# Eight-core diffusion block: four modulation-row chunks go from TensorE strips to VectorE sums, and eight from two stages into one

### What is the reference?

```python
mx = silu(c) @ w_mod + b_mod                      # 6 rows of 1024: the modulation
sh1, sc1, g1, sh2, sc2, g2 = split(mx, 6)
hx = modulate(rmsnorm(x, g_norm1), sh1, sc1)
hc = modulate(rmsnorm(ctx, g_norm1), csh1, csc1)
px = hx @ w_in                                    # q, k, v, Hyena, conformer, gates
...                                               # k, v of the context from hc; four mixers
x = x + g1 * (merged @ w_o)
x = x + g2 * swiglu(modulate(rmsnorm(x, g_norm2), sh2, sc2), w_ffn_in, w_ffn_out)
```

### What does the change do?

The second norm's eight `late` chunks all go into the projection stage, one behind each convolution from the second on and two behind the last. The first gate's four chunks become `late` 8 to 11, summed by VectorE behind the keys' norm, with one sum over partitions per half-row left to TensorE in heads 2 and 3. The second gate's chunks stay strips of TensorE in heads 4 to 7. The order of loads and the slots that join follow from that. `macc` becomes six tiles, at three addresses.

```diff
@@ -56,14 +56,13 @@
 
 
 CHUNKS = [("mod", j) for j in range(6)] + [("u", 0), ("mod", 6), ("mod", 7)]
-CHUNKS += [("u", 1), ("late", 0), ("u", 2), ("u", 3), ("late", 1)]
-CHUNKS += [("late", 2), ("kv", 0), ("kv", 1), ("late", 3), ("kv", 2), ("kv", 3)]
-CHUNKS += [("late", j) for j in range(4, 8)] + [("q", j) for j in range(2)] + [("own", j) for j in range(3 * NB)]
+CHUNKS += [("u", 1), ("late", 0), ("late", 1), ("u", 2), ("late", 2), ("u", 3)]
+CHUNKS += [("late", 3), ("late", 4), ("late", 5), ("kv", 0), ("late", 6), ("late", 7), ("kv", 1), ("kv", 2)]
+CHUNKS += [("late", 8), ("kv", 3)] + [("late", j) for j in range(9, 12)]
+CHUNKS += [("q", j) for j in range(2)] + [("own", j) for j in range(3 * NB)]
 for _h in range(HEADS):
     CHUNKS += [("gate", 2 * _h), ("gate", 2 * _h + 1)]
-    if _h == 1:
-        CHUNKS += [("row", 0), ("row", 1)]
-    if _h >= 2:
+    if _h >= 4:
         CHUNKS += [("row", _h)]
     if _h == 3:
         CHUNKS += [("branch", 0), ("branch", 1)]
@@ -84,8 +83,8 @@
 MOD_COLS = (D, D + HALF, 0, HALF)
 RAW_KB = (132, 140, 148, 80, 88, 68, 116, 124, 185, 20, 28, 177, 40, 48)
 SLOTS = 3
-JOINS = {("own", 2): 10, ("own", 3): 8, ("own", 8): 9, ("row", 0): 3, ("row", 1): 4, ("gate", 4): 12,
-         ("gate", 5): 13, ("gate", 10): 5, ("branch", 0): 11,
+JOINS = {("own", 2): 10, ("own", 3): 8, ("own", 8): 9, ("gate", 3): 3, ("gate", 4): 4, ("gate", 5): 12,
+         ("gate", 6): 13, ("gate", 10): 5, ("branch", 0): 11,
          ("branch", 6): 6, ("branch", 7): 7, ("wo", 0): 8, ("fi", 3): 9, ("fo", 0): 10}
 
 LEAVES = {("gate", 1): 8, ("gate", 2): 9, ("gate", 6): 10, ("gate", 8): 12, ("row", 4): 13, ("branch", 1): 11}
@@ -239,7 +238,7 @@
         o2 = at("o2", 185, [P, T])
         tap_t = at("tap_t", 189, [P, 4, DB])
         uo = at("uo", 112, [P, NB, P])
-        macc = at("macc", 193, [P, DB])
+        macc = [at(f"macc{g}", kb, [P, DB]) for g, kb in enumerate((193, 193, 193, 195, 193, 114))]
         dl = at("dl", 197, [P, DB])
 
         kraw = [at(f"kraw{t}", kb, [P, DB]) for t, kb in enumerate((185, 187, 189, 191, 195, 197, 162))]
@@ -512,13 +511,13 @@
                 elif CHUNKS[n] == ("own", 8):
 
                     sp.wait_ge(s_qtr, 1)
-                elif CHUNKS[n] == ("row", 0):
+                elif CHUNKS[n] == ("gate", 3):
 
                     sp.wait_ge(s_prod, NBLK)
                 elif CHUNKS[n] == ("branch", 0):
 
                     sp.wait_ge(s_utr, NBLK)
-                elif CHUNKS[n] == ("gate", 4):
+                elif CHUNKS[n] == ("gate", 5):
 
                     sp.wait_ge(s_hy, 1)
                 elif CHUNKS[n] == ("gate", 10):
@@ -733,7 +732,7 @@
                 pe.wait_ge(s_lacc, g + 1)
                 for i in range(4):
                     o = 5 * HALF + 2 * (4 * g + i)
-                    mm = mmul(ps[:, o:o + 2], macc[:, i * P:(i + 1) * P], ones[:, 0:2], start=True, stop=True)
+                    mm = mmul(ps[:, o:o + 2], macc[g][:, i * P:(i + 1) * P], ones[:, 0:2], start=True, stop=True)
                 mm.then_inc(s_lsum, 1)
 
             def mm3(o, a_hi, a_lo, b_hi, b_lo, start, stop):
@@ -783,6 +782,8 @@
                     kdft(7)
                     taps(4)
                     late_columns(0)
+                if s == 5:
+                    late_columns(1)
 
 
             def kv_tile(part, sub, i, t):
@@ -820,8 +821,8 @@
                                 mm = kv_tile(part, sub, i, t)
                     if sub < 3:
                         mm.then_inc(s_wused, 1)
-                    if part == 0 and sub == 1:
-                        late_columns(1)
+                    if part == 0 and sub < 2:
+                        late_columns(2 + sub)
 
 
             def group(o, x, kind, i, n, width=DB, start=True, stop=True, k0=0):
@@ -843,7 +844,6 @@
             own_x = ho[:, :, HALO:HALO + P]
 
 
-            late_columns(2)
             pe.wait_ge(s_kn, 1)
             for c in range(NB):
                 b = KT_BANK[c]
@@ -856,7 +856,6 @@
                 for t in range(KEYT):
                     mm = turn(ps[:, b * HALF + t * P:b * HALF + (t + 1) * P], kraw[t][:, c * P:(c + 1) * P])
                 mm.then_inc(s_ktr, 1)
-            late_columns(3)
 
             def q_turn():
                 pe.wait_ge(s_qn, 1)
@@ -952,17 +951,24 @@
 
                 g, kh = divmod(m, 2)
                 place = arrived(pe, "row", m)
-                if m == 0:
-                    pe.wait_ge(s_zhy, 1)
+                if m == 4:
                     pe.wait_ge(s_csl, 1)
-                if kh == 0 and g:
+                if kh == 0:
                     pe.wait_ge(s_rtaken, g)
                 strips(bank(7), place, kh).then_inc(s_used, 1)
 
             def gate_row_sum(g):
 
-                pe.wait_ge(s_rcp, g + 1)
-                mmul(bank(7), ones, lrow2[g % 2][:, :], start=True, stop=True).then_inc(s_rsum, 1)
+                if g == 0:
+                    pe.wait_ge(s_zhy, 1)
+                if g == 1:
+                    pe.wait_ge(s_rtaken, 1)
+                if g < 2:
+                    pe.wait_ge(s_lacc, 5 + g)
+                else:
+                    pe.wait_ge(s_rcp, g - 1)
+                part = macc[4 + g] if g < 2 else lrow2[g % 2]
+                mmul(bank(7), ones, part[:, :], start=True, stop=True).then_inc(s_rsum, 1)
 
             def inverse():
                 pe.wait_ge(s_hy, 1)
@@ -993,16 +999,14 @@
                 else:
                     pe.wait_ge(s_ownev, 3 * NB)
                 scores(h)
-                if h in (2, 4, 6):
-                    gate_row_sum(h // 2 - 1)
+                if h in ROW_SUM_AT:
+                    gate_row_sum(ROW_SUM_AT[h])
                 mm = group(bank(h % 2), own_x, "gate", 2 * h + 1, 4, start=False, k0=4)
                 mm.then_inc(s_used, 1)
                 turn_weights(h)
                 if h == 0:
                     inverse()
-                if h == 1:
-                    gate_strips(0)
-                if h:
+                if h >= 4:
                     gate_strips(h)
             values(HEADS - 1)
 
@@ -1123,8 +1127,6 @@
             def strips_out(g):
 
                 act.wait_ge(s_used, rank(WHERE["row", 2 * g + 1], read_by_pe))
-                if g >= 2:
-                    act.wait_ge(s_rsum, g - 1)
                 copy(lrow2[g % 2][:, :], bank(7)).then_inc(s_rcp, 1)
 
             def row_out(g):
@@ -1209,7 +1211,7 @@
             for t in range(KEYT):
                 act.wait_ge(s_kmm, t + 1)
                 if t == 0:
-                    act.wait_ge(s_lacc, 2)
+                    act.wait_ge(s_lsum, 4)
                     act.wait_ge(s_kfold, 1)
                 copy(kraw[t][:, :], bank(KV_BANK[t])).then_inc(s_kev, 1)
             act.wait_ge(s_kms, 1)
@@ -1224,8 +1226,6 @@
                     func(qsq[:, :], bank(4), ACT.Square).then_inc(s_qev, 1)
                 act.wait_ge(s_ktr, c + 1)
                 copy(kT[:, c, :], bank(KT_BANK[c], width=KEYS)).then_inc(s_kT, 1)
-            act.wait_ge(s_lsum, 4)
-            act.dma_start(xo_t[:, :], xown).then_inc(s_xown, 16)
             act.wait_ge(s_qms, 1)
             rsqrt(qr[:, 0, :], qr[:, 1, :], HD).then_inc(s_qrs, 1)
 
@@ -1272,10 +1272,14 @@
                 if h == 0:
                     act.wait_ge(s_utr, NBLK)
                     act.dma_start(modr[:, :, :], gbias).then_inc(s_gb, 16)
-                if h % 2:
+                if h in (5, 7):
                     strips_out(h // 2)
+                if h == 3:
+                    act.wait_ge(s_rsum, 1)
+                    act.dma_start(xo_t[:, :], xown).then_inc(s_xown, 16)
                 if h == 4:
                     act.wait_ge(s_lx, 1)
+                    act.wait_ge(s_rsum, 2)
                     func(lnq[:, :, :], cfo[:, :, :], ACT.Square).then_inc(s_lsq, 1)
                 if h == 5:
                     act.wait_ge(s_lv, 1)
@@ -1486,12 +1490,13 @@
                 ts(ho[:, :, 0:HALO], ho[:, :, 0:HALO], vcol("halo", 0), None, ALU.mult)
                 ts(ho[:, :, HALO + P:OWN], ho[:, :, HALO + P:OWN], vcol("halo", 1), None, ALU.mult).then_inc(s_ho, 1)
 
-            def late(m, acc):
+            def late(m):
 
                 g, kh = divmod(m, 2)
+                acc = macc[g]
                 place = arrived(dve, "late", m)
-                if kh == 0 and g:
-                    dve.wait_ge(s_lsum, g)
+                if kh == 0 and g in (1, 2, 4):
+                    dve.wait_ge(s_lsum, (0, 1, 2, 0, 3)[g])
                 for k in range(4):
                     wk, ck = place[:, k * DB:(k + 1) * DB], cs[:, 2 * (4 * kh + k):2 * (4 * kh + k) + 1]
                     if kh == 0 and k == 0:
@@ -1554,8 +1559,10 @@
                     dve.wait_ge(s_ch, 1)
                     tt(h_lo[:, :, T:TC], xr[:, :, T:TC], h_hi[:, :, T:TC].bitcast(F32),
                        ALU.subtract).then_inc(s_clo, 1)
-                if s in (1, 2, 4, 7):
-                    late((1, 2, 4, 7).index(s), macc)
+                if s:
```

(28 more changed lines are left out.)

### What does the profiler show before the change?

One profiled execution on the slowest core, in us unless ns is written; L12 is line 12 of the kernel. 1 busy time (PEld: TensorE's weight loads), 2 busy tenths in 40 slices (PEclk: granted clock), 3 DMA queues, 4 the chain that ended last, 5 costly groups with the idle time before them and its releaser, 6 DMA issues.

```text
span 567.7 us, 6508 instructions; the slowest of 8 cores (564.9 to 567.7 us)
## 1 busy us (share of the span) xinstructions
PE 543.4 (96%) x2498; PEld 387.0 (68%) x2498; DVE 405.1 (71%) x627; ACT 216.0 (38%) x255; POOL 90.3 (16%) x67
## 2 busy tenths in 40 slices
PE   2999999999999999989999999999999899999996
PEld 1334667778888888859888664555568657888885
DVE  3389667676759989343799889841229989988884
ACT  5657441210000020142211244434457568677762
POOL 0000043323425443000000100072090000000000
PEclk9999999999999999999999999999999999999999
DMA  8997912220620320679782799998779999999940
GB/s 224 340 323 256 273 70 75 74 75 0 202 72 24 148 75 7 215 214 311 284 305 83 207 325 342 341 331 268 264 249 292 350 339 346 345 345 325 344 163 37
DMA packets 21407, 125.80 MB, mean 222 GB/s; under 512 B 2176, under 2 KB 4352, under 8 KB 7680
## 3 DMA queue, kind: packets, MB, share of 16 engines
q1 hardware_dynamic: 19648, 120.62, 63.5%
q10 hardware_dynamic: 1728, 4.76, 2.9%
HBM read 124.85 MB, written 0.52 MB: 221 GB/s over the span
## 4 chain that ended last, share of the span: by engine, by line
PE 83%; DVE 8%; DMA 5%; ACT 2%; issue 1%; SPq 0%; DVEq 0%; ACTq 0%
PE ps L740 15%; PE ps L742 15%; PE ps L741 15%; PE ps L830 9%; PE ps L879 8%; DVE raw_lo L1754 4%; DMA raw<-in_w 4%; PE ps L611 2%; PE ps L633 2%; PE ps L641 2%; PE ps L921 2%; PE ps L947 2%; DMA dl<-in_deltas 1%; PE ps L691 1%; PE ps L897 1%; PE ps L898 1%
## 5 line engine op out<-in xcount | busy, mean ns | idle before, releaser
L1754 DVE TENSOR_TENSOR raw_lo<-raw,raw_hi 128x2048 fp32r<-128x2048 f32 x41 | 93.6, 2290 | 8.7 <-ACT raw_hi L1106 7.5
L1106 ACT ACTIVATE raw_hi<-raw 128x2048 fp32r<-128x2048 f32 x41 | 78.5, 1915 | 15.1 <-PE ps L742 14.2
L830 PE MATMUL ps<-raw,ho 128*128 128x512 f32 x144 | 66.0, 601 | 1.9 <-DMA raw<-in_w 1.9
L740 PE MATMUL ps<-h_hi,whi 128*128 128x512 f32 x128 | 52.4, 409 | 0.7 <-DVE h_lo L1426 0.5
L830 PEld LDWEIGHTS ps<-raw,ho 128*128 128x128 f32 x144 | 26.1, 190 | 37.7 <-issue 34.4
L742 PE MATMUL ps<-h_hi,wlo 128*128 128x512 f32 x128 | 50.0, 390 | 0.0
L741 PE MATMUL ps<-h_lo,whi 128*128 128x512 f32 x128 | 49.8, 389 | 0.0
L879 PEld LDWEIGHTS ps<-ho,raw 128*128 128x128 f32 x384 | 47.0, 190 | 3.8 <-issue 3.8
L879 PE MATMUL ps<-ho,raw 128*128 128x130 f32 (+1 forms) x384 | 47.5, 282 | 0.0
L740 PE MATMUL ps<-whi,h_hi 128*128 128x512 f32 x112 | 43.7, 390 | 0.0
L742 PE MATMUL ps<-whi,h_lo 128*128 128x512 f32 x112 | 43.6, 389 | 0.0
(11 more groups left out here) (254 smaller groups left out, 1001.4 us busy)
## 6 DMA issues: line engine op xcount, KB each, us to landing
raw<-in_w SPq DMA_DIRECT2D x98, 1024.0 KB, 12.1
mod_w<-in_w SPq DMA_DIRECT2D x8, 1024.0 KB, 19.9
xr<-in_xc SPq DMA_DIRECT2D x8, 512.0 KB, 12.2
a_b<-in_bias ACTq DMA_DIRECT2D x8, 320.0 KB, 10.1
raw<-in_w SPq DMA_DIRECT2D x2, 512.0 KB, 13.3
xr<-in_xc SPq DMA_DIRECT2D x1, 1024.0 KB, 12.1
modr<-in_gbias ACTq DMA_DIRECT2D x1, 1024.0 KB, 13.4
w_sb<-in_w SPq DMA_DIRECT2D x1, 768.0 KB, 15.5
```

Source lines behind the costliest of these rows:

```text
L740: mmul(o, a_hi, b_hi, start=start, stop=False)
L830: mm = mmul(o, x[:, k0 + k, :], place[:, k * width:(k + 1) * width], start=start and k == 0, stop=stop and k == n - 1)
L1106: return nc.scalar.activation(o, i, f, **kw)
L1754: tt(raw_lo[SLOT[WHERE[kind, i]]][:, :], place[:, :], hi_place(kind, i)[:, :].bitcast(F32), ALU.subtract).then_inc(s_lod, 1)
```

### How fast was the old version?

| | before |
|---|---|
| device time, median of 2 executions | 614.76 us (569.97 and 659.54) |
| profiled execution, its own time | 569.54 us |
| its span, slowest core (all cores) | 567.7 us (564.9 to 567.7) |
| TensorE / VectorE / ScalarE / GpSimd busy | 543.4 / 405.1 / 216.0 / 90.3 us |
| share of TensorE, of DMA, in the chain that ended last | 83%, 5% |
| moved by DMA | 125.80 MB, mean 222 GB/s |

### What was predicted before the run?

TensorE's order of work was taken to bound the kernel where the change acts, with the weight stream following at the end. The sum was 569.5 - 0.3 - 3.5 = about 565.7 us; predicted 566.0 us, range 562.5 to 570.5.

### Did it help?

The kernel needs nearly the same time, 0.45% less.

The median of all executions is 567.9 us (28 of them) against 570.1 us before (27). The ratio is 0.9955, 95% interval 0.9943 to 0.9966; it leaves out disturbed executions, such as the one of 659.54 us that makes the median of two in the table of before 614.76 us. Applied to 570.1 us it is 2.6 us less (1.9 to 3.2), which is within 2%. The profiled execution's span is 565.0 us against 567.7, and 563.7 against 566.5 in the mean of the eight cores.

What follows compares the result with a forecast made beforehand.

Steps and rivals of the forecast that it cites:

- TensorE's order bounds the kernel: Whole kernel: TensorE's order of work, 83% of the chain of waits, was claimed to bound it where the change acts.
- the weight stream at the end only follows: From the last head on: next slots open only after head 7's values, so time gained earlier moves the end too.
- VectorE's extra chunks fit between the pieces of the projection: Projection stage: VectorE idles long enough for four more chunks, but two behind the last piece fold the spectrum 2.9 us later.
- The values end about 2 us later: End of the values: about 2 us of delay from the later fold and two more column turns ahead of it.
- a wait of 0.5 to 1.5 us: TensorE behind the spectrum's fold: an estimated new wait of 0.5 to 1.5 us, after about 1.2 us of slack.
- TensorE's wait of 1.7 us for the queries' second chunk goes: Behind the keys: queries' chunks load earlier as VectorE's sums no longer wait for TensorE's columns, removing 1.7 us.
- the own projections begin 0 to 0.5 us earlier: Start of the own projections: 0 to 0.5 us earlier than before, entered in the sum as 0.3 us less.
- The strips are worth 3.8 to 4.0 us: Attention: four strip chunks removed from TensorE, two of them 1.9 us together, 3.8 to 4.0 us in all.
- what VectorE's conformer taps hold back: Ahead of head 4's layer norm sum: taps become the limit, idle only 0.66 and 1.82 us, less a 0.7 us row.
- 2.4 us arrive before head 4's layer norm: Attention ahead of head 4's layer norm sum: about 2.4 us of the strips' gain arrive.
- 1.1 us in head 4: Head 4 in attention: 1.1 us more gained, as it loses its row sum.
- Less weight traffic in heads 1 to 3 gives nothing: Heads 1 to 3: less weight traffic gains nothing, as TensorE hardly waited for it.

Runs made afterwards that it cites:

- strips with loads: Second norm's eight chunks all in the projection stage, first gate's four still TensorE strips with loads in attention, against the kernel before; medians 582.79 and 582.71 us.

### Why was the prediction right in direction and optimistic in size?

The prediction was 566.0 us, 4.1 us below the measured median of before, and 3.8 us less by its own sum; measured were 567.9 us, and 2.6 us less by the ratio. The main cause of the gain is that four groups of strip matmuls left TensorE in the attention stage, which shortened it from 98.64 to 95.58 us. With only these matmuls put back, on constants and without their loads, attention took 98.60 us and the kernel as long as before (1.0003, interval 0.9985 to 1.0021).

Places are counted below from the end of the first modulation, at about 62 us, as means of the eight cores; the last values are TensorE's last product of weights and values in attention. "A turn" is the eight small matmuls, 0.8 us, that turn a summed half-row into columns.

- *TensorE's order bounds the kernel, and the weight stream at the end only follows.* Right. From the last values to the end it took 147.80 us before and 147.89 after, so the gain there arrived whole.
- *VectorE's extra chunks fit between the pieces of the projection, except that the filter's spectrum is folded 2.9 us later.* Right in mechanism. The fold came 3.64 us later: 0.8 us is a turn that now stands in front of TensorE's last piece, which the prediction counted for TensorE and not for the fold, and 2.8 us the chunk (one operation of 0.5 us and three of 0.75; the four that the prediction cites take 3.11 us). That the chunk cost no more than its own time was luck: three subtractions of GpSimd, each of which can hold VectorE up for about 2 us, fell into VectorE's stretch up to the fold in both kernels, and after the change a fourth began 2.7 us behind the fold's end.
- *The values end about 2 us later.* Measured +2.44 us: two turns of 0.8 us and about 0.8 us of wait and restart. The prediction's own terms, the turns and a wait of 0.5 to 1.5 us, give 2.1 to 3.1 us, and it took 2. That the fold sets the values' start was shown by one added operation of 0.8 us ahead of it, which moved everything up to the last values by 0.77 us.
- *TensorE's wait of 1.7 us for the queries' second chunk goes, and one turn of 0.8 us, which gives it all back, so that the own projections begin 0 to 0.5 us earlier.* This step failed: they begin 0.39 us later. The values end 2.44 us later instead of 2. The wait gave back 1.3 us instead of 1.7, and the turn 0.8 us as forecast: from the first query matmul to the first own projection the time fell from 9.73 to 8.44 us when only the wait was removed, in the kernel before, by a separate tile for the last half-row (the last values came 1.36 us earlier), and to 7.68 us with the whole change. The mechanism held. The size had been read on one core (1, the slowest), where that stretch took 10.39 us; six of eight cores had 9.2 to 9.8 us. On core 1 the two sides do cancel (191.34 us before, 191.28 after). A second turn, taken away at the end of the values, brought nothing, as TensorE then waits for their eviction, 1.3 us instead of 0.5; the prediction had not counted it.
- *The strips are worth 3.8 to 4.0 us, less what VectorE's conformer taps hold back; 2.4 us arrive before head 4's layer norm, 1.1 us in head 4.* Right in mechanism, a little large: 2.26 and 0.80 us. The 2.4 us are VectorE's limit, not the strips' worth. The terms shown for it (0.66 + 1.82 - 0.7) give 1.8 us; the rest is time by which the taps were done ahead of the layer norm's sum before, which the prediction did not name. On the core it was read on, 2.4 us arrived. The 1.1 us is the row sum that left head 4 (it went to head 3): its two matmuls span 1.1 us in the timeline, but the next group starts 0.96 us behind their start and is itself 0.1 us shorter than without them, and the stretch from head 4's layer norm to the last values became 0.80 us shorter. The taps as a limit were shown by cutting them from 31 to 24: attention fell by another 1.41 us, to 94.17 us. So the strips' removal is worth 4.4 us (98.60 - 94.17) where VectorE holds nothing back, more than forecast, and the taps kept 1.4 us of it.
- *Less weight traffic in heads 1 to 3 gives nothing.* Right: strips without loads and strips with loads both gave 98.60 us.

Added up, +0.39 - 0.08 - 3.06 = -2.75 us to the last values (the middle term is the own projections' stage), against a forecast of -3.8 us. Of the difference of about 1.05 us, 0.7 us lies ahead of the own projections (the values' end and the wait, 0.4 us each, less the 0.2 us by which the forecast took -0.3 us where its terms give -0.5) and 0.4 us in attention.

The second norm's part of the change, run alone, left the last values 0.23 us later than before. It is the price of the room that the first gate's sums need behind the keys, not a gain.

### What carries over to other kernels?

Work taken off the bounding engine is worth its time only until the second engine's work between the same two meeting points becomes the longer one: add up that engine's idle time over the whole stretch, not ahead of one instruction. Here strips worth 4.4 us gave 3.06 us, and VectorE held back the rest. Read a wait on all cores before it is put into a sum; it differed by 1.7 us between cores of one execution. And where a filler task is put ahead of a signal, look which engine waits for the signal: here the projection stage had room for seven of the eight chunks, and the eighth delayed the fold.

### What did the runs show of the hardware?

**A VectorE operation that meets GpSimd's subtraction waits for its end.** Timelines of VectorE and GpSimd, core 2 of the kernel after:

```profile
199.94 1.40 DVE L1571 SCALAR_TENSOR_TENSOR kspec<-k0c,v_sb,kspec 128x512 f32<-128x512 f32 x2
...
196.59 3.43 DVE L1571 SCALAR_TENSOR_TENSOR kspec<-kspec,v_sb 128x512 f32<-128x512 f32 x2
...
196.10 2.71 POOL L571 TENSOR_TENSOR wlo<-raw,whi 128x1024 fp32r<-128x1024 f32 x1
...
175.50 2.77 DVE L1505 SCALAR_TENSOR_TENSOR macc<-raw,cs,macc 128x512 f32<-128x512 f32 x1
...
175.01 2.71 POOL L571 TENSOR_TENSOR wlo<-raw,whi 128x1024 fp32r<-128x1024 f32 x1
```

Two multiply-adds take 1.40 us alone and 3.43 us when they meet GpSimd's subtraction of 2.71 us. Over all 42 of the multiply-adds into `macc`, which have the same form, the times (minimum, median, maximum in ns) are:

```profile
L1505 DVE SCALAR_TENSOR_TENSOR macc<-raw,cs,macc x42: 750/752/2769, 95.2 to 244.6; 128x512 f32<-128x512 f32 x42
```

The one at 2769 ns, a sum of the last chunk, began at 175.5 us, 0.5 us into a subtraction of GpSimd, and ended 0.6 us behind it. The Trainium skill, "SBUF — State Buffer", section "SBUF: two separate sides", says that a VectorE operation with two inputs in SBUF (where the tiles lie) and a GpSimd operation that reads SBUF take one port pair as an exclusive lock for the whole instruction. By that rule, the traces agree. A delay of VectorE can jump by this: 3.1 us of added work ahead of the fold cost 5.86 us, as one more subtraction of GpSimd met the fold's last two operations (4.15 us instead of 1.42); 0.8 us of added work cost 0.76 us.

**A pause of 6.1 us of TensorE cost more than itself.** Waits of 0.3 and 1.05 us ahead of the values left the granted clock at 1.00. With 3.1 us of VectorE work added ahead of the fold the wait was 6.1 us; after it the mean granted clock was 0.56 and 0.76 in the next two stretches of 5 us, which mixes the low level of 1.2 GHz with the full 2.4 GHz, and the values ended 8.5 us later for a fold 5.9 us later. TensorE's timeline behind the pause (these figures and rows are of core 3):

```profile
207.45 0.63 PE L740 MATMUL ps<-wlo,h_hi 128*128 128x512 f32 x1
207.88 0.63 PE L741 MATMUL ps<-whi,h_lo 128*128 128x512 f32 x1
...
212.99 0.39 PE L739 MATMUL ps<-whi,h_hi 128*128 128x512 f32 x1
213.22 0.39 PE L740 MATMUL ps<-wlo,h_hi 128*128 128x512 f32 x1
```

The matmuls start 0.43 us apart and, 5 us later, 0.23 us apart. About 13 of them at the wider pitch make up the 2.6 us by which the values fell behind the fold. On cores 0 and 1 a clock of 0.81 for some 160 us came on top; no run shows why there and not on the others. The Trainium skill, "TensorE: Matmul & The Clock Gate", section "Part 1: The HAM clock gate", names these two levels and says that idleness brings the lower one. By that rule, the trace agrees.

**A clock of 0.81 at the end, on one chip and by pairs of cores.** On one of the chips used, some or all of the cores were granted 0.81 from about 460 us to the end and took 577 to 583 us, while the others kept 1.00 and took 564 to 572 us. It was so for the kernel before as well, by its cores' spans and their mean clock of 0.96. The cores changed in pairs: in one execution of the kernel after with the strip matmuls put back, cores 6 and 7 kept 1.00 (567.6 and 565.5 us) beside cores 4 and 5 at a mean of 0.96 (581.4 and 579.2 us). A difference of 1 us between kernels was to be read there only from the places ahead of it.
